# One 512-column product of the high weights with both halves of the activation, in place of two 256-column products

## The chip, the cores and the metric

The kernel runs on one core of a Trainium2 chip. Times are device microseconds of that core; lower is better. TensorE is called PE here, VectorE DVE, ScalarE ACT and GpSimd POOL, as in the profile.

## What is computed

The reference runs two transformer blocks over 256 tokens of width 1024 in float32. The first block has two layers, each a mixer followed by a gated feed forward of inner width 2816; the second has one layer more with 16 meta tokens, a mixer, a feed forward with a small convolution, and a final norm. What the change touches is this part of the first block, for both of its layers:

```
def swiglu(u, w_gate, w_up, w_down):
    return (silu(u @ w_gate) * (u @ w_up)) @ w_down

u = rms_norm(h, g_ffn[layer])
h = h + swiglu(u, w_gate[layer], w_up[layer], w_down[layer])
```

and the last product of the second block, `stream = stream + (silu(a) * b_) @ ffn_down[l]`.

## The kernel before

**Split products.** Every float32 operand is split in two float32r parts: `hi` is the value rounded, `lo` is the value less `hi`. A product is then three matmuls summed in PSUM: hi by hi, the stationary operand's hi by the moving one's lo, and its lo by the moving one's hi. In `product` these are three lines, which the trace calls L560, L561 and L565; in the feed forwards the weights are stationary and the activation (`u_hi`, `u_lo` or `a_hi`, `a_lo`) moves. The line numbers of the trace and the operands' names beside them follow the instruction that a record was put down to, so a row's names may be those of its neighbour among the three.

**Units.** Weights come in units of 256 output columns (`UC`), for the feed forward over all 1024 input rows, 128x2048 elements in SBUF. SyncE loads a unit into one of four `raw` buffers; ACT rounds it into `w_hi` (L376, in `split_hi`); DVE subtracts to give `w_lo` (L392, in `split_lo`); PE then does 2 tiles x 8 row blocks x 3 matmuls = 48 matmuls of 256 tokens each (`two_tiles`). ACT and DVE split unit u+2 at the step in which PE's results of unit u are handled (`AHEAD` is 2), and the rings of `w_hi` and `w_lo` have four buffers.

**Order.** There is no planner: each engine runs its own list of units in the order of `Phase.steps`, five turns of four units and two more in the feed forward (`ph_ffn0`, `ph_ffn1`, 22 units, of which gate units have even k and up units odd k), and waits on semaphores that count. In `ffn_act` and `ffn_dve` a step is: split unit u+2; then handle unit u. A gate unit is scaled by the root (`scaled`, shown as L871) on DVE and goes through Silu on ACT (L950); an up unit is multiplied by the gate on DVE (L978), rounded to `a_hi` on ACT (L953) and subtracted to `a_lo` on DVE (L957). At the start, units 2, 3 and 4 are split before unit 0 is handled, the squares' sum is finished by PE in the middle of unit 2 (`late_sums`), and ACT takes the root, loads the table of Silu (L946) and only then comes to unit 0.

**Down projections.** `ph_down0` and `ph_down1` (and `ph_down2` of the second block) have 16 units, four to a group of 256 output columns; their row blocks are 6, 6, 5 and 5 (`DOWN_KT`), so a unit has 36 or 30 matmuls. When a group is done, DVE scales it and adds it to `h` (L837, L842), ACT and DVE make the next activations from it, and ACT takes squares. When the first group's activations stand, POOL adds a table that the next mixer needs (L1218).

**halved.** In a few places the last matmul of a unit's first tile is issued as two matmuls of 128 columns each (L555): in the fourth unit of each turn of a feed forward and the second unit of its first turn, and in three of each eight units of a down projection.

PSUM has 8 banks of 512 float32; a unit's two tiles have a bank each and use 256 columns of it, and four such pairs of banks take turns. PE may write a pair again once `pair_read` of it has been raised.

## Time and profile before

| | us |
|---|---|
| median of 3 runs | 1103.77 |
| lowest and highest run | 1102.12, 1105.26 |
| the profiled execution (its span) | 1101.6 |
| PE busy in the span | 1075.1 (98%) |
| DVE busy | 755.7 (69%) |
| ACT busy | 576.8 (52%) |

The profiled execution has no time of its own beside its span, from the first instruction to the last; it lies 2.2 us under the median of the runs. PE's busy time counts a matmul from its start to its modelled end, 0.28 us for 256 columns, and these overlap: the distance between two starts is what a matmul costs in a stream, and that is read from the timeline.

### The profile page before, as it was taken

The numbers are of one execution on the slowest core, as the hardware profiler recorded it, in microseconds if no ns is written. First come the engines' busy times: TensorE is split into PE (matmuls) and PEld (weight loads), VectorE is DVE, ScalarE is ACT, GpSimd is POOL, SyncE is SP. The second block draws the span as 40 slices with busy tenths as digits, with TensorE's granted clock in tenths as the row PEclk, the third lists the DMA queues.
The fourth block names the chain that finished last, engine by engine and source line by source line (L and its number), as shares of the span: only waits on it lengthen the run. The fifth ranks groups of instructions, "written<-read, shape, count | busy, mean of one in ns | idle before, by whom it ended". The sixth has DMA issues, their size and how long they took to land.

```text
span 1101.6 us, 22324 instructions
## 1 busy us (share of the span) xinstructions
PE 1075.1 (98%) x8816; PEld 1051.7 (95%) x8816; DVE 755.7 (69%) x1233; ACT 576.8 (52%) x851; POOL 220.3 (20%) x202
## 2 busy tenths in 40 slices
PE   7998999999999999999999999999999999999997
PEld 6997999999999999999999899999899989999997
DVE  6777565655767675756555769997987667887652
ACT  5667564444554564544444544446668355655542
POOL 1431030000231110300000267785450000000000
PEclk9999999999999999999999989999999999999999
DMA  8734366657675433666556544454334545554451
GB/s 271 216 106 151 97 193 196 197 164 217 217 241 162 148 121 114 188 195 192 157 187 196 167 142 131 149 174 130 111 118 160 168 139 165 194 182 151 157 183 39
DMA packets 187942, 181.36 MB, mean 165 GB/s; under 512 B 17952, under 2 KB 186285, under 8 KB 187868
## 3 DMA queue, kind: packets, MB, share of 16 engines
q1 hardware_dynamic: 187323, 178.23, 51.2%
q0 software_dynamic: 544, 2.10, 0.7%
q8 instruction: 51, 0.84, 0.3%
q14 instruction: 24, 0.19, 0.1%
HBM read 179.27 MB, written 1.05 MB: 164 GB/s over the span
## 4 chain that ended last, share of the span: by engine, by line
PE 90%; DVE 4%; ACT 3%; issue 1%; DMA 1%; SPq 0%; DVEq 0%; ACTq 0%
PE ps L560 27%; PE ps L561 27%; PE ps L565 26%; DVE w_lo L392 2%; ACT w_hi L376 1%; DMA raw<-in_ev_w_in 1%; PE ps L2169 1%; PE ps L1985 1%; PE ps L2107 1%; PE ps L1992 1%; PE ps L555 1%; PE ps L2176 1%; PE ps L2005 0%; PE ps L2004 0%; PE ps L1826 0%
## 5 line engine op out<-in xcount | busy, mean ns | idle before, releaser
L392 DVE TENSOR_TENSOR w_lo<-raw,w_hi 128x2048 fp32r<-128x2048 f32 (+3 forms) x157 | 333.7, 2139 | 136.1 <-ACT w_hi L376 136.0
L376 ACT ACTIVATE w_hi<-raw 128x2048 fp32r<-128x2048 f32 (+3 forms) x182 | 316.3, 1753 | 32.2 <-PE ps L565 21.6
L560 PE MATMUL ps<-u_hi,w_hi 128*128 128x256 f32 x944 | 264.6, 280 | 3.1 <-DVE w_lo L2347 2.2
L561 PE MATMUL ps<-u_lo,w_hi 128*128 128x256 f32 x944 | 261.5, 277 | 0.0
L565 PE MATMUL ps<-u_hi,w_lo 128*128 128x256 f32 x932 | 258.1, 277 | 0.0
L560 PE MATMUL ps<-m_hi,w_hi 128*128 128x258 f32 (+2 forms) x792 | 231.4, 292 | 3.7 <-DVE m_lo L522 2.5
L561 PE MATMUL ps<-m_lo,w_hi 128*128 128x258 f32 (+2 forms) x792 | 226.2, 286 | 0.0
L565 PE MATMUL ps<-m_hi,w_lo 128*128 128x258 f32 (+2 forms) x786 | 224.6, 286 | 0.0
L560 PEld LDWEIGHTS ps<-u_hi,w_hi 128*128 128x128 f32 x944 | 177.6, 188 | 4.1 <-DVE w_lo L2347 2.6
L561 PEld LDWEIGHTS ps<-u_lo,w_hi 128*128 128x128 f32 x944 | 177.4, 188 | 0.2
L565 PEld LDWEIGHTS ps<-u_hi,w_lo 128*128 128x128 f32 x932 | 175.3, 188 | 0.0
L560 PEld LDWEIGHTS ps<-m_hi,w_hi 128*128 128x128 f32 x792 | 152.1, 192 | 5.7 <-issue 4.8
L561 PEld LDWEIGHTS ps<-m_lo,w_hi 128*128 128x128 f32 x792 | 151.9, 192 | 0.6
L565 PEld LDWEIGHTS ps<-m_hi,w_lo 128*128 128x128 f32 x786 | 150.7, 192 | 0.0
L560 PE MATMUL ps<-a_hi,w_hi 128*128 128x256 f32 x528 | 147.3, 279 | 0.7 <-DVE w_lo L392 0.7
L561 PE MATMUL ps<-a_lo,w_hi 128*128 128x256 f32 x528 | 145.8, 276 | 0.0
L565 PE MATMUL ps<-a_hi,w_lo 128*128 128x256 f32 x511 | 141.2, 276 | 0.0
L404 POOL TENSOR_TENSOR w_lo<-raw,w_hi 128x512 fp32r<-128x512 f32 (+1 forms) x100 | 126.1, 1294 | 68.0 <-ACT w_hi L376 61.2
L479 POOL TENSOR_TENSOR work<-work 128x512 f32<-128x512 f32 (+2 forms) x15 | 30.7, 2044 | 523.3 <-ACT work L893 279.2
L560 PEld LDWEIGHTS ps<-a_hi,w_hi 128*128 128x128 f32 x528 | 99.2, 188 | 1.1 <-DVE w_lo L392 1.1
L561 PEld LDWEIGHTS ps<-a_lo,w_hi 128*128 128x128 f32 x528 | 99.2, 188 | 0.0
L565 PEld LDWEIGHTS ps<-a_hi,w_lo 128*128 128x128 f32 x511 | 95.9, 188 | 0.0
(369 smaller groups left out, 1704.2 us busy)
## 6 DMA issues: line engine op xcount, KB each, us to landing
raw<-in_w_in SPq DMA_DIRECT2D x24, 1024.0 KB, 5.4
raw<-in_w_gate SPq DMA_DIRECT2D x22, 1024.0 KB, 5.3
raw<-in_w_up SPq DMA_DIRECT2D x22, 1024.0 KB, 5.4
raw<-in_ffn_up SPq DMA_DIRECT2D x22, 1024.0 KB, 5.1
raw<-in_w_down SPq DMA_DIRECT2D x16, 768.0 KB, 4.9
raw<-in_od_w_qkv SPq DMA_DIRECT2D x12, 1024.0 KB, 5.3
raw<-in_w_down SPq DMA_DIRECT2D x16, 640.0 KB, 4.3
raw<-in_ev_w_in SPq DMA_DIRECT2D x7, 1024.0 KB, 10.2
```

What stands on the lines that cost most here:

```text
L376: nc.scalar.activation(w_hi[t % RING][:, 0:n], raw[t % RAW][:, 0:n], ACT.Copy).then_inc(hi_done, 1)
L392: nc.vector.tensor_tensor(w_lo[t % RING][:, 0:n], raw[t % RAW][:, 0:n], w_hi[t % RING][:, 0:n].bitcast(F32), ALU.subtract).then_inc(lo_don ...
L404: a = nc.gpsimd.tensor_tensor(w_lo[t % RING][:, cols], raw[t % RAW][:, cols], w_hi[t % RING][:, cols].bitcast(F32), ALU.subtract)
L479: nc.gpsimd.tensor_tensor(first, first, paired(work)[:, j, :, 0:n], ALU.add).then_inc(sem("sq_folded"), 1)
L555: mm = nc.tensor.matmul(out_ap[:, cols], a_l, b_h[:, cols], start=False, stop=stop and cols.start > 0)
L560: nc.tensor.matmul(out_ap, a_h, b_h, start=start and n == 0, stop=False)
L561: nc.tensor.matmul(out_ap, a_h, b_l, start=False, stop=False)
L565: mm = nc.tensor.matmul(out_ap, a_l, b_h, start=False, stop=stop and last)
L1985: nc.tensor.matmul(ck_bank(n)[:, P:CK_W], q_pad_c[:, n % 4, P:T1], k_c[:, n // 2, :], start=True, stop=True)\
L1992: mm = nc.tensor.transpose(ps[:, 5, at:at + P], p3[:, n % 2, at:at + P], ident)
L2107: nc.tensor.matmul(dsa_bank(n)[:, lo:hi], q_d[:, n, 2 + b * P:2 + (b + 1) * P], dsa_keys(k_d[:, n // 4, :], b), start=True, stop=False)
L2169: nc.tensor.matmul(rot_bank(r), rot, raw_ap, start=True, stop=True).then_inc(sem("rot_done"), 1)
```

## The change

The hi and lo halves of the first block's activation `u` and of the feed forward's activation `a` are laid in one tensor each, so that one access reads both halves of a row block. The high weights are multiplied by both in one 512-column matmul that fills a whole bank: hi by hi in the first half of it, hi by lo in the second; the low weights are added to the second half in a 256-column matmul. So a row block has two matmuls in place of three, and a tile's result is the sum of two halves of a bank. ACT copies the second half to SBUF and DVE adds the first when it is read. It is done in `ph_ffn0` and `ph_ffn1`, and in the first three of the four groups of all three down projections; the fourth group stays as it was. The half-width matmuls (L555) are gone from the phases that are changed. `ph_down0` and `ph_down1` are no longer a loop (`peel=1`), and so split every unit at its own width; in the loop the last two splits of each turn had the width 2048 of a unit of the next phase.

```diff
-    ph_down0 = Phase(plan, 16, 8, group=4, widths=DOWN_WIDTHS)
+    ph_down0 = Phase(plan, 16, 8, group=4, widths=DOWN_WIDTHS, peel=1)
...
+    def wide_tile(bank, s, nk, col, both, x0=0, start=True, stop=True):
+        hi, lo = pw(w_hi[s], nk, UC), pw(w_lo[s], nk, UC)
+        cols = slice(col, col + P)
+        for kt in range(nk):
+            nc.tensor.matmul(ps[:, bank, :], hi[:, kt, cols], both[:, :, x0 + kt, :], start=start and kt == 0, stop=False)
+            mm = nc.tensor.matmul(ps[:, bank, T1:2 * T1], lo[:, kt, cols], both[:, 0, x0 + kt, :], start=False,
+                                  stop=stop and kt == nk - 1)
+        return mm
...
 def down_unit(name, ph, i, k):
         for t in range(2):
-            mm = feature_tile(ps[:, 2 * p + t, 0:T1], s, nk, UC, t * P, lambda kt: a_hi[:, kt, :],
-                              lambda kt: a_lo[:, kt, :], x0=k0, start=k % 4 == 0, stop=k % 4 == 3,
-                              halved=t == 0 and (k == 1 or k % 4 == 3))
+            if i * ph.groups + k // 4 < D // UC - 1:
+                mm = wide_tile(2 * p + t, s, nk, t * P, a_both, x0=k0, start=first, stop=last)
+            else:
+                mm = feature_tile(ps[:, 2 * p + t, 0:T1], s, nk, UC, t * P, lambda kt: a_hi[:, kt, :], lambda kt: a_lo[:, kt, :],
+                                  x0=k0, start=first, stop=last)
...
+    def down_ap(ph, j):
+        return paired(work)[:, j, :, META:T2] if ph is ph_down1 else paired(work)[:, j, :, 0:T1]
+    def rest_ap(p):
+        return ps[:, 2 * p:2 * p + 2, T1:2 * T1]
...
 def residual_dve(ph, cols, group=1, late=None, roots=None):
+                if wide:
+                    nc.vector.wait_ge(sem("down_rest"), DOWNS.index(ph) * (D // UC - 1) + j + 1)
+                    nc.vector.tensor_tensor(product_ap, pair_ap(p, n), product_ap, ALU.add).then_inc(sem("down_summed"), 1)
+                    nc.vector.wait_ge(sem("down_summed"), DOWNS.index(ph) * (D // UC - 1) + j + 1)
                 if roots is not None:
-                    for t in range(2):
-                        out_ap = ps[:, 2 * p + t, 0:n]
-                        nc.vector.tensor_tensor(out_ap, out_ap, roots, ALU.mult).then_inc(sem("down_scaled"), 1)
+                    scaled(product_ap, product_ap).then_inc(sem("down_scaled"), 1)
...
 def residual_act(ph, cols, group=1, late=None):
+                if ph in DOWNS and j < D // UC - 1:
+                    nc.scalar.wait_ge(unit_done, ph.unit(i, k) + 1)
+                    nc.scalar.activation(down_ap(ph, j), rest_ap(ph.pair(k)), ACT.Copy).then_inc(sem("down_rest"), 1)
...
 def ffn_act(name, ph):
+            nc.scalar.wait_ge(unit_done, ph.unit(i, k) + 1)
             if k % 2 == 0:
-                nc.scalar.wait_ge(pair_read[p], ph.used_before(i, k) + 1)
+                nc.scalar.wait_ge(sem("ffn_up"), j + (FFN[name] + 1))
+                nc.scalar.activation(act_g[:, s], rest_ap(p), ACT.Copy).then_inc(sem("gate_rest"), 1)
+                nc.scalar.wait_ge(sem("ffn_gate"), j + (FFN[name] + 1))
                 nc.scalar.activation(act_g[:, s], act_g[:, s], ACT.Silu).then_inc(sem("silu_done"), 1)
             else:
-                nc.scalar.wait_ge(pair_read[p], ph.used_before(i, k) + 1)
+                nc.scalar.wait_ge(sem("ffn_lo"), j + (FFN[name] + 1))
+                nc.scalar.activation(act_a[:, s], rest_ap(p), ACT.Copy).then_inc(sem("up_rest"), 1)
+                nc.scalar.wait_ge(sem("ffn_up"), j + (FFN[name] + 3))
                 nc.scalar.activation(paired(a_hi)[:, j], act_a[:, s], ACT.Copy).then_inc(sem("ffn_hi"), 1)
...
 def ffn_dve(name, ph):
-                scaled(act_g[:, s], pair_ap(p, T1)).then_inc(pair_read[p], 1)
+                nc.vector.wait_ge(sem("gate_rest"), j + (FFN[name] + 1))
+                nc.vector.tensor_tensor(act_g[:, s], pair_ap(p, T1), act_g[:, s], ALU.add).then_inc(pair_read[p], 1)
+                nc.vector.wait_ge(pair_read[p], ph.used_before(i, k) + 1)
+                scaled(act_g[:, s], act_g[:, s]).then_inc(sem("ffn_gate"), 1)
                 continue
+            nc.vector.wait_ge(sem("up_rest"), j + (FFN[name] + 1))
+            nc.vector.tensor_tensor(act_a[:, s], pair_ap(p, T1), act_a[:, s], ALU.add).then_inc(pair_read[p], 1)
+            nc.vector.wait_ge(pair_read[p], ph.used_before(i, k) + 1)
             nc.vector.wait_ge(sem("silu_done"), j + (FFN[name] + 1))
-            nc.vector.wait_ge(sem("ffn_lo"), j + (FFN[name] + 1))
-            nc.vector.tensor_tensor(act_a[:, s], pair_ap(p, T1), act_g[:, s], ALU.mult)\
-                .then_inc(pair_read[p], 1)
+            nc.vector.tensor_tensor(act_a[:, s], act_a[:, s], act_g[:, s], ALU.mult).then_inc(sem("ffn_up"), 1)
```

Where the program puts these instructions shows in each engine's list. On ACT, in the loop over the turns of `ph_ffn0`, the stretch from the end of one split to the handling of the next unit reads so before (L950 is Silu of a gate unit, L953 the rounding of an up unit, in square brackets the semaphores waited for):

```order
L949 REGISTER_ALU
L950 ACTIVATE acts<-acts 128x512 [waits pair_read0]
L368 REGISTER_ALU
L95 REGISTER_ALU [waits raw_landed0]
L376 ACTIVATE w_hi<-raw 128x2048 [waits unit_done]
L953 ISA [waits pair_read1]
L953 ACTIVATE a_hi<-acts 128x512
```

and so after the change, where L998 and L1003 are the copies out of PSUM, L1000 is Silu and L1005 the rounding:

```order
L995 REGISTER_ALU
L997 ISA [waits unit_done]
L998 ACTIVATE acts<-ps 128x512 [waits ffn_up]
L1000 ACTIVATE acts<-acts 128x512 [waits ffn_gate]
L372 REGISTER_ALU
L95 REGISTER_ALU [waits raw_landed0]
L380 ACTIVATE w_hi<-raw 128x2048 [waits unit_done]
L995 REGISTER_ALU
L1003 ACTIVATE acts<-ps 128x512 [waits ffn_lo,unit_done]
L1004 REGISTER_ALU
L1005 ISA [waits ffn_up]
L1005 ACTIVATE a_both<-acts 128x512
```

A copy has come between the split and each of the two operations, and it waits for PE alone (`unit_done`); Silu and the rounding still stand behind what DVE gives, and the next split (L380) behind Silu. On DVE, the same stretch of the loop before (L871 scales a gate unit, L978 multiplies an up unit, L957 makes `a_lo`):

```order
L392 TENSOR_TENSOR w_lo<-raw,w_hi 128x2048 [waits hi_done]
L969 REGISTER_ALU
L871 TENSOR_TENSOR acts<-ps,rstd 128x512 [waits unit_done]
L384 REGISTER_ALU
L392 TENSOR_TENSOR w_lo<-raw,w_hi 128x2048 [waits hi_done]
L969 REGISTER_ALU
L976 ISA [waits unit_done]
L978 TENSOR_TENSOR acts<-ps,acts 128x512 [waits ffn_lo,silu_done]
L957 ISA [waits ffn_hi]
L957 TENSOR_TENSOR a_lo<-acts,a_hi 128x512
```

and after (L1026 and L1032 are the additions of the two halves, L916 scales, L1035 multiplies):

```order
L396 TENSOR_TENSOR w_lo<-raw,w_hi 128x2048 [waits hi_done]
L1021 REGISTER_ALU
L1025 ISA [waits unit_done]
L1026 TENSOR_TENSOR acts<-ps,acts 128x512 [waits gate_rest]
L1027 REGISTER_ALU
L916 TENSOR_TENSOR acts<-acts,rstd 128x512 [waits pair_read0]
L388 REGISTER_ALU
L396 TENSOR_TENSOR w_lo<-raw,w_hi 128x2048 [waits hi_done]
L1021 REGISTER_ALU
L1032 TENSOR_TENSOR acts<-ps,acts 128x512 [waits up_rest,unit_done]
L1035 TENSOR_TENSOR acts<-acts 128x512 [waits silu_done,pair_read1]
```

An addition now stands behind each split (L396), and the operation that ACT waits for comes after it, with a wait of its own for the addition.

## Rows read from the trace of the kernel before

**Rows 1.** The page: the span, PE, and the chain that ended last by engine.

```profile
span 1101.6 us, 22324 instructions
...
PE 1075.1 (98%) x8816; PEld 1051.7 (95%) x8816; DVE 755.7 (69%) x1233; ACT 576.8 (52%) x851; POOL 220.3 (20%) x202
...
PE 90%; DVE 4%; ACT 3%; issue 1%; DMA 1%; SPq 0%; DVEq 0%; ACTq 0%
```

**Rows 2.** Busy time by stretch, both feed forwards, in the order that the heading row gives.

```profile
core 0: us, PE busy (x) PEld busy (x) DVE busy (x) ACT busy (x) POOL busy (x), PEclk, DMA share, GB/s
159.50:258.00 98.50, 98.50 (x871) 98.50 (x870) 59.47 (x46) 43.09 (x36) 0.00 (x0) 1.00 0.56 176
461.50:560.00 98.50, 98.50 (x871) 98.50 (x870) 59.50 (x46) 43.08 (x36) 0.00 (x0) 1.00 0.56 176
```

**Rows 3.** Waits of all engines, 159 to 250 us: total, times, longest.

```profile
DVE w_lo L392 <- ACT w_hi L376: 30.6, 17, 2.5
ACT a_hi L953 <- DVE acts L978: 27.4, 9, 3.1
ACT acts L950 <- DVE acts L871: 23.7, 8, 3.0
```

**Rows 4.** Timeline of ACT, one turn of the first feed forward: start, length, idle before.

```profile
184.71 1.91 ACT L376 ACTIVATE w_hi<-raw 128x2048 fp32r<-128x2048 f32 x1
189.58 0.64 ACT L950 ACTIVATE acts<-acts 128x512 f32<-128x512 f32 x1 [2.96 <-DVE acts L871]
190.12 1.91 ACT L376 ACTIVATE w_hi<-raw 128x2048 fp32r<-128x2048 f32 x1
195.08 0.63 ACT L953 ACTIVATE a_hi<-acts 128x512 f32 x1 [3.06 <-DVE acts L978]
195.62 1.90 ACT L376 ACTIVATE w_hi<-raw 128x2048 fp32r<-128x2048 f32 x1
```

**Rows 5.** Timeline of DVE, the same stretch.

```profile
186.65 2.29 DVE L392 TENSOR_TENSOR w_lo<-raw,w_hi 128x2048 fp32r<-128x2048 f32 x1 [1.00 <-ACT w_hi L376]
188.86 0.69 DVE L871 TENSOR_TENSOR acts<-ps,rstd 128x512 f32<-128x512 f32 x1
...
194.27 0.68 DVE L978 TENSOR_TENSOR acts<-ps,acts 128x512 f32<-128x512 f32 x1
```

**Rows 6.** Timeline of ACT and DVE together, start of the first feed forward.

```profile
152.23 1.28 ACT L946 ACT_TABLE_LOAD   x1
...
157.50 1.90 ACT L376 ACTIVATE w_hi<-raw 128x2048 fp32r<-128x2048 f32 x1
...
159.43 2.29 DVE L392 TENSOR_TENSOR w_lo<-raw,w_hi 128x2048 fp32r<-128x2048 f32 x1 [2.50 <-ACT w_hi L376]
```

**Rows 7.** Timeline of PE, steady stretch: 19 steps from first to last.

```profile
179.77 0.28 PE L560 MATMUL ps<-u_hi,w_hi 128*128 128x256 f32 x1
...
181.93 0.28 PE L561 MATMUL ps<-u_lo,w_hi 128*128 128x256 f32 x1
```

**Rows 8.** Timeline of PE, after the sums in unit 2: 4 steps.

```profile
151.32 0.28 PE L565 MATMUL ps<-u_hi,w_lo 128*128 128x256 f32 x1
...
151.79 0.28 PE L560 MATMUL ps<-u_hi,w_hi 128*128 128x256 f32 x1
```

**Rows 9.** Timeline of PE, a product in two half widths.

```profile
156.62 0.34 PE L555 MATMUL ps<-u_hi,w_lo 128*128 128x128 f32 x2
...
156.97 0.28 PE L561 MATMUL ps<-u_lo,w_hi 128*128 128x256 f32 x1
```

**Rows 10.** Timeline of PE, 512-column products.

```profile
92.59 0.40 PE L560 MATMUL ps<-w_hi,lat_hi 128*128 128x512 f32 x1
92.82 0.40 PE L561 MATMUL ps<-w_lo,lat_hi 128*128 128x512 f32 x1
93.06 0.39 PE L565 MATMUL ps<-w_hi,lat_lo 128*128 128x512 f32 x1
```

**Rows 11.** Timeline of POOL, first down projection.

```profile
276.63 4.06 POOL L1218 TENSOR_TENSOR bias_h<-bias_h,const 128x1792 f32<-128x1792 f32 x1 [14.01 <-DVE u_lo L866]
```

**Rows 12.** Timeline of PE, the same time.

```profile
282.09 0.38 PE L560 MATMUL ps<-a_hi,w_hi 128*128 128x256 f32 x1 [0.54 <-DVE w_lo L392]
```

More of the change, by code:

```diff
@@ L234, in build @@
     with ExitStack() as s:
-        a_hi = sb("a_hi", [P, FT, T1], F32R, scope=s)
-        a_lo = sb("a_lo", [P, FT, T1], F32R, scope=s)
+        a_both = sb("a_both", [P, 2, FT, T1], F32R, scope=s)
+        a_hi, a_lo = a_both[:, 0], a_both[:, 1]
         acts = sb("acts", [P, KT, T1], scope=s)
@@ L323, in build @@
     ph_ffn1 = Phase(plan, 2 * DFF // UC, 4, first=1)
-    ph_down1 = Phase(plan, 16, 8, group=4, widths=DOWN_WIDTHS)
+    ph_down1 = Phase(plan, 16, 8, group=4, widths=DOWN_WIDTHS, peel=1)
     MIX_UNITS = [("cg", 0), ("cv", 0), ("ki", 0), ("qi", 0), ("qi", 1), ("cg", 1), ("cv", 1), ("kp", 0), ("q", 0),
@@ L621, in down_unit, with wide_unit @@
             nc.tensor.wait_ge(sem("ffn_lo"), 2 + FFN[name] + (k0 + nk + 1) // 2)
+        first, last = k % 4 == 0, k % 4 == 3
         for t in range(2):
-            mm = feature_tile(ps[:, 2 * p + t, 0:T1], s, nk, UC, t * P, lambda kt: a_hi[:, kt, :],
-                              lambda kt: a_lo[:, kt, :], x0=k0, start=k % 4 == 0, stop=k % 4 == 3,
-                              halved=t == 0 and (k == 1 or k % 4 == 3))
-        mm.then_inc(unit_done, 1)
+            if i * ph.groups + k // 4 < D // UC - 1:
[3 more added lines that the diff above has]
+                                  x0=k0, start=first, stop=last)
+        mm.then_inc(unit_done, 1)
+    def wide_unit(ph, i, k, ready=None, between=None):
+        s, p = begin_unit(ph, i, k)
+        if ready is None:
+            wide_tile(2 * p, s, KT, 0, u_both)
+            if between is not None:
+                between()
+            mm = wide_tile(2 * p + 1, s, KT, P, u_both)
+        else:
+            hi, lo = pw(w_hi[s], KT, UC), pw(w_lo[s], KT, UC)
+            for kt in range(KT):
+                nc.tensor.wait_ge(sem("xl_done"), split_at[ready] + kt + 1)
+                for t in range(2):
+                    cols = slice(t * P, (t + 1) * P)
+                    nc.tensor.matmul(ps[:, 2 * p + t, :], hi[:, kt, cols], u_both[:, :, kt, :], start=kt == 0, stop=False)
+                    mm = nc.tensor.matmul(ps[:, 2 * p + t, T1:2 * T1], lo[:, kt, cols], u_both[:, 0, kt, :], start=False,
+                                          stop=kt == KT - 1)
+        mm.then_inc(unit_done, 1)
+    def down_ap(ph, j):
+        return paired(work)[:, j, :, META:T2] if ph is ph_down1 else paired(work)[:, j, :, 0:T1]
+    def rest_ap(p):
+        return ps[:, 2 * p:2 * p + 2, T1:2 * T1]
     def pair_ap(p, n):
@@ L833, in residual_dve @@
                 nc.vector.wait_ge(unit_done, ph.unit(i, k) + 1)
+                wide = ph in DOWNS and j < D // UC - 1
+                product_ap = down_ap(ph, j) if wide else pair_ap(p, n)
+                down = D // UC * DOWNS.index(ph) + j if ph in DOWNS else None
+                if wide:
+                    nc.vector.wait_ge(sem("down_rest"), DOWNS.index(ph) * (D // UC - 1) + j + 1)
+                    nc.vector.tensor_tensor(product_ap, pair_ap(p, n), product_ap, ALU.add).then_inc(sem("down_summed"), 1)
+                    nc.vector.wait_ge(sem("down_summed"), DOWNS.index(ph) * (D // UC - 1) + j + 1)
                 if roots is not None:
-                    for t in range(2):
-                        out_ap = ps[:, 2 * p + t, 0:n]
-                        nc.vector.tensor_tensor(out_ap, out_ap, roots, ALU.mult).then_inc(sem("down_scaled"), 1)
+                    scaled(product_ap, product_ap).then_inc(sem("down_scaled"), 1)
+                    nc.vector.wait_ge(sem("down_scaled"), down + 1)
                 for t in range(2):
-                    if roots is not None:
-                        nc.vector.wait_ge(sem("down_scaled"), KT * DOWNS.index(ph) + j * 2 + (t + 1))
                     hv = paired(h)[:, j, t, cols]
-                    nc.vector.tensor_tensor(hv, hv, ps[:, 2 * p + t, 0:n], ALU.add)\
-                        .then_inc(pair_read[p] if t else sem("half_added"), 1)
+                    nc.vector.tensor_tensor(hv, hv, product_ap[:, t, :], ALU.add).then_inc(pair_read[p] if t else sem("half_added"), 1)
                 if late is not None:
@@ L986, in ffn_pe @@
                 nc.tensor.wait_ge(sem("ln_done"), norm_at[name][0] + 1)
-            two_tiles(ph, i, k, n, u_h(n), u_l(n), name if k == 0 else None,
-                      (lambda: late_sums(name)) if late and k == 2 else None,
-                      k == (3 if name in LATE else 1) or late and k == 1)
+            if name in LATE:
+                wide_unit(ph, i, k, name if k == 0 else None, (lambda: late_sums(name)) if late and k == 2 else None)
+            else:
+                two_tiles(ph, i, k, n, u_h(n), u_l(n), name if k == 0 else None, halved=k == 1)
     def down_pe(name, ph):
```

11 lines of the change are left out of this document (8 added, 3 removed).

## The prediction

> **What bounds the kernel now.** I read the page first. PE is busy for 1075.1 of 1101.6 us and nine tenths of the chain that ended last are its matmuls [rows 1], so the reader may think that only PE counts. The windows say the same of both feed forwards: PE full, clock 1.00, DVE at 60% and ACT at 44% [rows 2]. Shares of busy time hide how the idle rest is spent, so I read the waits next. From 159 to 250 us DVE waited 30.6 us for ACT's `w_hi`, 17 times, and ACT waited 27.4 and 23.7 us for DVE's two results, 9 and 8 times [rows 3]. Nobody waited for PE or for a transfer. ACT and DVE wait for each other, in turns: they form a ring, and the question is how long one turn of it is.
>
> The timelines give it. ACT starts a split at 184.71, the next at 190.12 and the next at 195.62, 5.41 and 5.50 apart, 5.455 in the mean [rows 4]. The links of the first: `w_hi` to `w_lo` 1.94 (184.71 to 186.65), `w_lo` to the scaling 2.21 (to 188.86), scaling to Silu 0.72 (to 189.58), Silu to the next split 0.54 (to 190.12); together 5.41 [rows 4, 5]. None of them has slack.
>
> PE's side: 19 steps of a 256-column matmul took 181.93 - 179.77 = 2.16 us, 0.1137 each [rows 7], and a unit has 48, 5.46 us. A product in two half widths costs more: two products there take 156.97 - 156.62 = 0.35, where two steps are 0.23, so 0.12 more [rows 9]; once in four units, 0.03. PE needs 5.49 per unit. So PE and the ring are level within 0.04 us: PE is full, and the ring is full too. The page shows the first and not the second.
>
> How far the ring is ahead: the `w_lo` for unit 5 ended at 159.43 + 2.29 = 161.72 [rows 6]. The half widths at 156.62 are the end of the first tile of unit 3, so its second tile starts at 156.8, unit 4 at 156.8 + 24 x 0.1137 = 159.5 and unit 5 at 165.0. The lead is 3.3 us, all that a longer ring can eat before PE waits.
>
> **What the change costs on PE.** A row block had three 256-column products, 3 x 0.1137 = 0.341. It now has one of 512 and one of 256. The trace has products of 512 float32r columns: their starts at 92.59, 92.82 and 93.06 are 0.235 apart [rows 10]. There is a slower state of the stream too: after the float32 sums 4 steps took 151.79 - 151.32 = 0.47, 0.118 each, and the steps are 0.1137 again behind a pair of half widths [rows 8, 9]. 0.235 is twice 0.118, and twice 0.1137 is 0.227. A 512-column product so far costs what its columns cost, not less. I price the row block at 0.235 + 0.113 = 0.348, 0.007 more than before. The bounds: above, 0.235 + 0.118 = 0.353. Below: the clock of these stretches is 1.00 [rows 2], the 2.4 GHz level, at which 256 columns are 0.1067; if the 0.007 over that belonged to a product's start and not to its columns, 512 columns would take 0.220 and the row block 0.334, 0.007 less than before. I take 0.348, since it comes from products of this width.
>
> The Trainium skill ("TensorE: Matmul & The Clock Gate", Back-to-back issue gap) has a gap of N/2.4 + 2.5 ns at full clock, 216 ns for 512 columns and 109 for 256. By it and this trace's 114 for the second product the row block would be 330 ns, 11 less than before. This case's rows are above the rule for both widths, 113.7 and 235.
>
> Row blocks that change: 2 x 22 x 16 = 704 in the feed forwards and 3 x 3 x 44 = 396 in the down projections, 1100. Where PE sets the end they cost 7 ns each; where the ring does, nothing, as a PE unit of 16 x 0.348 = 5.57 is still under the ring below.
>
> **What it costs in the ring.** By the order of instructions, a gate unit's step is now: split, copy of the second half (ACT), addition (DVE), scaling (DVE), Silu (ACT), next split. The copy waits only for PE's unit, done long before, and DVE is then in `w_lo` for 2.2 us; a copy of 128x512 is like Silu's 0.64 [rows 4], so it is hidden there. In the first units, where no split runs beside it, it isn't. The addition is not hidden: it stands behind `w_lo`, and the scaling waits for it. It reads PSUM and SBUF and writes 128x512, as L978 does in 0.68 [rows 5]; with the 0.03 that a waiting instruction starts after its releaser (188.86 + 0.69 to 189.58) it is 0.72. The gate step is 5.41 + 0.72 = 6.13. For an up unit it is 5.50 + 0.72 = 6.22, and the multiplication now has two waits behind a running operation, with a register value between: L953 starts 0.13 after L978's end (194.27 + 0.68 to 195.08) where L950 starts 0.03 after L871's [rows 4, 5], so I add 0.10: 6.32. Bounds: 0 and 0.2. Mean 6.22, against PE's 5.49: 0.73 per unit, and PE waits for `w_lo` in each.
>
> What is late next is each following split, and with it the loads and the end of the feed forward. Step by step, for one feed forward:
>
> - Start. ACT leaves the table load at 153.51 [rows 6]. Unit 0: copy 0.67, addition 0.72, and the scaling 0.71, which was done under the table load. Unit 1: the copy starts when Silu is issued, 0.54 + 0.67 - 0.72 + 0.72 = 1.21. Unit 2: its copy lies under the making of `a_lo`, 0.72. Sum 4.0. The split for unit 5 moves from 157.50 to 161.5 and its `w_lo` ends at 165.8; PE wanted it at 165.0. PE waits 0.8.
> - Units 5 to 21: 16 x 0.73 = 11.7. Running sum 12.5.
> - Down projection, second and third unit: their splits are the tail of the ring while PE's units get shorter, 12 and 12 row blocks. The second: addition, scaling, Silu, then 1536 columns; I make it 0.7. The third stands behind unit 21's rounding and a table load of 1.28 as in [rows 6]: addition 0.72, multiplication 0.82, rounding, load, a split of 1280; 2.0 us late. In the second layer some small work on ACT stands there too, 1.3 more. Running sum 15.2 and 16.5.
> - First group read: copy 0.67 and addition 0.72 ahead of the scaling. In the first layer the same place has POOL's 4.06 us operation over DVE's next `w_lo`, and PE waited 0.54 for it [rows 11, 12]; the stall grows by 1.4. The other groups have over 2 us of lead there, and it costs nothing. 16.6 and 16.5.
> - PE-bound stretch: units 0 to 2 and ten units of the down projection, some 150 row blocks x 0.007 = 1.0, less six pairs of half widths x 0.12 = 0.7. 16.9 and 16.8.
> - The third down projection has no ring before it: 132 x 0.007 - 6 x 0.12 = 0.2.
>
> Sum 16.9 + 16.8 + 0.2 = 33.9. Loop overhead and the exact widths that `peel` gives (1536 for 2048 twice a layer, on ACT and DVE) lie under PE's 15 us per group and are costed at nothing; if that cover were gone they would give back 1 us a layer. The profiled 1101.6 becomes 1135.5, and as it lies 2.2 us under the median of the runs, 1103.8 becomes **1138**.
>
> **The rivals.**
>
> Ring hidden, PE alone, slower or level (6%). If the additions found room (DVE does idle 30.6 / 17 = 1.8 us a unit [rows 3], but while it waits for `w_hi`, after the addition in its order), only PE's price would count: 1100 x 0.007 - 30 x 0.12 = +4.1, 1108; at 0.353 it is +9.6, 1113.
>
> PE gains (4%), the other sign. If the start of a product carries all that a step costs over its columns, the row block is at my lower bound of 0.334: 1100 x 0.007 + 30 x 0.12 = 11.3 less, 1092.5. For it speaks only that three products become two; against it are the three 512-column starts. It decides only if the ring's turn gets below PE's unit, which would then be 16 x 0.334 = 5.34: the ring is 5.455 already without any addition, so an addition must cost less than nothing there. By the page of the Trainium skill named above (TensorE: Matmul & The Clock Gate, Back-to-back issue gap) it would be 1100 x 0.011 + 3.6 = 15.7 less, 1088.
>
> Waits dearer than I think (5%): if each of the two new waits, in gate units too, cost 0.2, the ring's turn is 6.5 and 2 x 17 x 0.25 = 8.5 more is lost: 1147 and above.
>
> **How the numbers follow.** The forecast, ring as the bound, has 85%. Inside it, the low end has no extra wait for the up units (-0.1 in each of 16 or so, -1.7) and row blocks at 0.334, which count only in the 430 outside the ring (2 x 150 + 132, x 0.014 = -6.0): 1130, and 1128 with the 1.6 us by which single runs differ from their median. The high end has 0.2 for the waits (+1.7), 0.353 on PE (430 x 0.005 = +2.2), the same 1.6, and 3 for the start of the down projections, the part that I know least: 1147. The range 1128 to 1147 leaves out the rivals and a little of either tail. 0.3% of this kernel, 3.3 us, is about what a measurement can tell from no change. Faster 4%, within it 2%, slower 94%.
>
> **What the profile after would show.** PE in both feed forwards with idle time of some 0.7 us before each unit, released by DVE's `w_lo`, and its busy share in these windows near 90%; splits on ACT 6.1 and 6.3 us apart; additions and copies of 0.6 to 0.7 us; waits of ACT for DVE longer by 0.7 each; 512-column products 0.235 apart from the next start. I am wrong if splits are still 5.5 apart, if the copy stands in the ring's path, or if PE has no idle time ahead of units.

## The result and the profile after

The changed kernel takes **1140.95 us** (median of 4 runs, 1139.02 to 1142.26) against 1103.49 us for the kernel before on the same chip: a ratio of **1.0336, 95% interval 1.0319 to 1.0354**. It is slower by 37 us. The forecast was 1138 (1128 to 1147). The profiled execution has a span of 1137.2 us, 35.6 over that of before [rows 1].

The page of the changed kernel: the span, busy time by engine, and the chain that ended last by engine.

```profile
span 1137.2 us, 19954 instructions
...
PE 1097.3 (96%) x7687; PEld 1012.5 (89%) x7687; DVE 789.1 (69%) x1278; ACT 601.1 (53%) x904; POOL 220.8 (19%) x202
...
PE 75%; DVE 10%; ACT 8%; issue 5%; ACTq 0%; DMA 0%; DVEq 0%; SPq 0%
```

The chain tells it: PE's part fell from 90% [rows 1] to 75%, and DVE, ACT and the issue between them went from 8% to 23%. The busy shares alone (96, 69, 53) look almost as before.

Where the time went is read stage by stage. Both kernels are cut at the same seven places, where PE ends a unit: up to the first feed forward; first feed forward with its down projection; (the part between, 113.1 us before and 112.9 after, left out); second feed forward with its down projection; the beginning of the second block; (the rest of it, 371.2 and 371.3, left out); third down projection. Columns as in [rows 2]; the second number of a row is its length. The changed kernel:

```profile
0.00:132.90 132.90, 120.83 (x916) 114.06 (x917) 88.76 (x170) 80.58 (x157) 31.07 (x55) 0.97 0.57 170
132.90:338.60 205.70, 198.03 (x1155) 170.06 (x1154) 135.43 (x126) 103.30 (x119) 19.91 (x9) 1.00 0.58 180
...
451.50:658.50 207.00, 199.52 (x1153) 171.27 (x1152) 131.50 (x122) 104.07 (x123) 15.77 (x7) 0.99 0.53 165
658.50:692.60 34.10, 32.06 (x236) 30.57 (x235) 23.78 (x48) 17.12 (x29) 20.16 (x19) 0.95 0.51 157
...
1063.90:1128.50 64.60, 64.56 (x417) 57.97 (x415) 31.19 (x35) 25.41 (x28) 2.60 (x2) 1.00 0.38 123
```

The kernel before:

```profile
0.00:131.20 131.20, 118.46 (x916) 111.49 (x917) 89.02 (x170) 80.64 (x157) 30.60 (x55) 1.00 0.58 173
131.20:319.60 188.40, 187.86 (x1651) 187.55 (x1650) 119.64 (x104) 91.86 (x94) 19.92 (x9) 1.00 0.63 199
...
432.70:620.80 188.10, 187.84 (x1650) 187.57 (x1649) 115.64 (x100) 92.78 (x98) 15.78 (x7) 1.00 0.59 185
620.80:658.40 37.60, 35.42 (x237) 33.77 (x236) 23.80 (x49) 17.13 (x30) 20.12 (x19) 0.86 0.41 126
...
1029.60:1092.90 63.30, 63.09 (x554) 62.70 (x552) 29.27 (x32) 23.85 (x25) 2.60 (x2) 1.00 0.39 126
```

The three changed stages grew by 17.3, 18.9 and 1.3, together 37.5. The other four sum to -1.9, and that is the granted clock: 0.97 against 1.00 ahead of the change (+1.7), 0.95 against 0.86 in the beginning of the second block (-3.5). The second feed forward has 0.99 after the change, a stretch at the 1.2 GHz level just behind a stall of PE's; I put about 1.5 of its 18.9 there, an estimate from its five row blocks, which start 0.64 apart and not 0.353. PE's busy time in the first feed forward's stage grew by 10.2 (187.9 to 198.0), its idle time by 7.1 (0.5 to 7.7).

Inside the first feed forward, the waits of all engines from 159 to 250 us (of before [rows 3]):

```profile
ACT a_both L1005 <- DVE acts L1035: 24.6, 8, 3.3
DVE w_lo L396 <- ACT w_hi L380: 24.4, 14, 2.5
ACT acts L1000 <- DVE acts L916: 24.0, 8, 3.2
...
PE ps L577 <- DVE w_lo L396: 3.0, 11, 0.5
```

ACT and DVE wait for each other as before, some 3 us at a time. New is the last row: PE, which waited for nobody, waits before nearly every unit for `w_lo`, 0.2 to 0.3 us as the profile counts it, from the modelled end of the last matmul.

ACT through one turn (of before [rows 4]) and DVE in the same stretch ([rows 5]):

```profile
188.30 1.90 ACT L380 ACTIVATE w_hi<-raw 128x2048 fp32r<-128x2048 f32 x1
190.11 0.58 ACT L1003 ACTIVATE acts<-ps 128x512 f32<-128x512 f32 x1
193.98 0.63 ACT L1005 ACTIVATE a_both<-acts 128x512 f32 x1 [3.30 <-DVE acts L1035]
194.52 1.90 ACT L380 ACTIVATE w_hi<-raw 128x2048 fp32r<-128x2048 f32 x1
...
200.65 1.90 ACT L380 ACTIVATE w_hi<-raw 128x2048 fp32r<-128x2048 f32 x1
```

```profile
190.24 2.29 DVE L396 TENSOR_TENSOR w_lo<-raw,w_hi 128x2048 fp32r<-128x2048 f32 x1 [2.50 <-ACT w_hi L380]
192.44 0.68 DVE L1032 TENSOR_TENSOR acts<-ps,acts 128x512 f32<-128x512 f32 x1
193.16 0.69 DVE L1035 TENSOR_TENSOR acts<-acts 128x512 f32<-128x512 f32 x1
```

Splits start 6.22 (188.30 to 194.52) and 6.13 (to 200.65) apart, where they were 5.50 and 5.41: each link is as before, plus one, the addition, 192.44 to 193.16 = 0.72. The copy (190.11) starts and ends while DVE is in `w_lo` (190.24 to 192.53), and the idle time of ACT behind it is 3.30 where it was 3.06 [rows 4].

PE inside a unit, a row block of one 512- and one 256-column product:

```profile
182.33 0.28 PE L578 MATMUL ps<-u_split,w_lo 128*128 128x256 f32 x1
182.44 0.40 PE L577 MATMUL ps<-u_split,w_hi 128*128 128x512 f32 x1
182.68 0.28 PE L578 MATMUL ps<-u_split,w_lo 128*128 128x256 f32 x1
...
183.39 0.28 PE L578 MATMUL ps<-u_split,w_lo 128*128 128x256 f32 x1
```

Three row blocks from 182.33 to 183.39 are 0.353 each, where three products of 256 took 0.341: the wide product 0.235, the narrow one 0.118. A unit of 16 is 5.65.

### The profile page after: what moved, and what is told of

The parts are those of the page before. It is cut to its first block, busy times and chain, and to the rows that moved or that the text cites. A ratio compares the mean times of both kernels' runs of the same rounds, so it can differ in the third digit from the quotient of the medians.

```text
span 1137.2 us, 19954 instructions
## 1 busy us (share of the span) xinstructions
PE 1097.3 (96%) x7687; PEld 1012.5 (89%) x7687; DVE 789.1 (69%) x1278; ACT 601.1 (53%) x904; POOL 220.8 (19%) x202
## 4 chain that ended last, share of the span: by engine, by line
PE 75%; DVE 10%; ACT 8%; issue 5%; ACTq 0%; DMA 0%; DVEq 0%; SPq 0%
PE ps L564 16%; PE ps L565 16%; PE ps L569 16%; PE ps L577 10%; ACT w_hi L380 5%; PE ps L578 5%; DVE w_lo L396 3%; PE ps L659 2%; PE ps L660 1%; DVE acts L1035 1%; DVE acts L1032 1%; DVE acts L916 1%; DVE acts L1026 1%; PE ps L2042 1%; PE ps L2226 1%
## 5 line engine op out<-in xcount | busy, mean ns | idle before, releaser
L396 DVE TENSOR_TENSOR w_lo<-raw,w_hi 128x2048 fp32r<-128x2048 f32 (+3 forms) x157 | 330.6, 2122 | 128.4 <-ACT w_hi L380 128.2
L380 ACT ACTIVATE w_hi<-raw 128x2048 fp32r<-128x2048 f32 (+3 forms) x182 | 314.0, 1743 | 23.2 <-DMA raw<-in_ev_w_in 8.9
L577 PE MATMUL ps<-u_split,w_hi 128*128 128x512 f32 x512 | 185.1, 403 | 7.0 <-DVE w_lo L396 6.9
L577 PE MATMUL ps<-a_both,w_hi 128*128 128x512 f32 x396 | 142.7, 403 | 5.6 <-DVE w_lo L396 5.5
L578 PE MATMUL ps<-u_split,w_lo 128*128 128x256 f32 x512 | 143.8, 281 | 0.0
L577 PEld LDWEIGHTS ps<-u_split,w_hi 128*128 128x128 f32 x512 | 96.2, 188 | 37.8 <-DVE w_lo L396 14.1
L578 PE MATMUL ps<-a_both,w_lo 128*128 128x256 f32 x396 | 111.9, 282 | 0.0
L577 PEld LDWEIGHTS ps<-a_both,w_hi 128*128 128x128 f32 x396 | 75.2, 190 | 26.0 <-DVE w_lo L396 7.5
L578 PEld LDWEIGHTS ps<-u_split,w_lo 128*128 128x128 f32 x512 | 96.1, 188 | 0.1
L2684 DVE SCALAR_TENSOR_TENSOR ps<-cin,conv_w,ps 128x256 f32<-128x256 f32 x224 | 92.5, 478 | 0.0
L564 PE MATMUL ps<-o_hi,w_hi 128*128 128x256 f32 (+1 forms) x256 | 73.8, 288 | 3.4 <-DVE o_lo L2506 2.8
L578 PEld LDWEIGHTS ps<-a_both,w_lo 128*128 128x128 f32 x396 | 75.1, 190 | 0.0
## 6 DMA issues: line engine op xcount, KB each, us to landing
raw<-in_ev_w_in SPq DMA_DIRECT2D x7, 1024.0 KB, 10.2
```

The source lines that it names most:

```text
L380: nc.scalar.activation(w_hi[t % RING][:, 0:n], raw[t % RAW][:, 0:n], ACT.Copy).then_inc(hi_done, 1)
L396: nc.vector.tensor_tensor(w_lo[t % RING][:, 0:n], raw[t % RAW][:, 0:n], w_hi[t % RING][:, 0:n].bitcast(F32), ALU.subtract).then_inc(lo_don ...
L564: nc.tensor.matmul(out_ap, a_h, b_h, start=start and n == 0, stop=False)
L577: nc.tensor.matmul(ps[:, bank, :], hi[:, kt, cols], both[:, :, x0 + kt, :], start=start and kt == 0, stop=False)
L578: mm = nc.tensor.matmul(ps[:, bank, T1:2 * T1], lo[:, kt, cols], both[:, 0, x0 + kt, :], start=False, stop=stop and kt == nk - 1)
L2684: nc.vector.scalar_tensor_tensor(out=ends if w == taps else own, in0=cin[:, tile, w + META:w + T2], scalar=conv_w[:, tile, w:w + 1], in1=e ...
```

## The experiments

The theory: two costs, of which the larger one decides where it is the larger. (1) The addition, 0.72 a unit, stands in the ACT-DVE ring of the feed forwards and makes it 6.17 in the mean. (2) A row block costs PE 0.012 more. Rivals: PE's products are the whole cost; or copies and group reads are. All ratios are to the kernel before, run beside them.

| kernel | median us | ratio (95% interval) |
|---|---|---|
| the change | 1140.95 | 1.0336 (1.0319 to 1.0354) |
| 1 change, final step one unit later | 1116.34 | 1.0118 (1.0100 to 1.0136) |
| 2 new products alone | 1113.58 | 1.0089 (1.0069 to 1.0109) |
| 3 old products, one more DVE operation | 1130.71 | 1.0248 (1.0227 to 1.0269) |
| 4 as 1, with half widths | 1118.46 | 1.0134 (1.0109 to 1.0159) |
| 5 down projections alone | 1109.56 | 1.0040 (1.0025 to 1.0056) |
| 6 as 1, wide product cut in two | 1101.61 | 0.9972 (0.9962 to 0.9982) |
| 7 before, one half-width pair per layer | 1100.38 | 0.9967 (0.9956 to 0.9978) |
| 8 as 7, final step one unit later | 1100.90 | 0.9967 (0.9955 to 0.9980) |
| 9 change, wide product cut in two | 1135.52 | 1.0290 (1.0251 to 1.0330) |
| 10 change without the copies | 1133.80 | 1.0262 (1.0245 to 1.0280) |
| 11 feed forwards alone | 1135.23 | 1.0281 (1.0264 to 1.0298) |
| 12 before, no half-width pair | 1111.78 | 1.0068 (1.0051 to 1.0084) |

**1. The ring opened.** ScalarE's Silu or rounding of a unit, and VectorE's `a_lo`, come one unit later; no operation is left out.

```
 ffn_act, each unit:
                 split_hi(ph, i, k)
+            ffn_final(name, <the unit before>)     # wait for DVE's result; Silu or rounding
             nc.scalar.wait_ge(unit_done, ph.unit(i, k) + 1)
             nc.scalar.activation(..., rest_ap(p), ACT.Copy)
-            wait for DVE's result of this unit; Silu or rounding
 ffn_dve: ffn_lo of the unit before, behind split_lo
```

> The changed kernel with its ring opened: in both feed forwards ScalarE makes the Silu or the rounding of a unit one unit later, behind the next split, and VectorE makes a_lo one unit later, behind the next w_lo. Every addition and every copy is still there, the products are the same. Ring theory: VectorE's results no longer stand between one split and the next, so the two engines are back to their own work (about 4.0 us a unit for VectorE), PE sets the pace with 5.65 a unit (16 row blocks of 0.353), and the time falls to before plus 1100 row blocks x 0.012 less 30 pairs of half widths x 0.12, plus some 3 at the starts of the down projections: 1103.5 + 9.9 + 3 = 1116 (1111 to 1121); w_hi splits 5.65 apart. Rival, the products on PE or its waits for something else are the cost: nothing changes, 1141.

Measured 1116.3: 24.6 of the 37 us are gone, with every copy and addition still there. ACT's timeline shows why, one unit of it:

```profile
185.86 1.91 ACT L380 ACTIVATE w_hi<-raw 128x2048 fp32r<-128x2048 f32 x1
187.66 0.62 ACT L991 ACTIVATE a_both<-acts 128x512 f32 x1
191.09 0.60 ACT L1011 ACTIVATE acts<-ps 128x512 f32<-128x512 f32 x1 [2.81 <-PE ps L660]
191.59 1.91 ACT L380 ACTIVATE w_hi<-raw 128x2048 fp32r<-128x2048 f32 x1
```

ACT now waits for PE (2.81) and not for DVE; its splits are 5.57 to 5.73 apart, 5.65 in the mean, PE's unit. The larger part of the cost is the ring, shown.

**2. The new products alone**, with ScalarE and VectorE as before.

```
-  copies of rest_ap(p), additions of the two halves, their waits
   wide_tile, wide_unit, down_unit as changed
```

> The changed kernel with the 512-column products alone: no copy and no addition, ScalarE and VectorE work as before the change; the second half of each product (hi by lo and lo by hi) is made and never read, so the output leaves these two terms out. Ring theory: ring of 5.46, PE unit of 5.65, PE sets the pace, 1103.5 + 1100 x 0.012 - 30 x 0.12 = 1113.4 (1110 to 1117). Rival, the cost is in PE's products: 1141. If the 512-column products gained anything, it would be below 1103.5.

Measured 1113.6, as the ring theory had it. PE never waits for the splits of the feed forwards and still loses 9.9 us: the second cost, 1100 row blocks of 0.012 less the 30 pairs. The rival "PE's products are the whole cost" falls, and so does "512 columns gain".

**3. The other half: old products, one more operation in DVE's order.**

```
+                scaled(act_g[:, s], pair_ap(p, T1)).then_inc(sem("extra_gate"), 1)
+                nc.vector.wait_ge(sem("extra_gate"), j + (FFN[name] + 1))
                 scaled(act_g[:, s], pair_ap(p, T1)).then_inc(pair_read[p], 1)
 (and the multiplication of the up unit likewise)
```

> The kernel before with one more VectorE operation of 128x512 in each unit of both feed forwards: the scaling of a gate unit and the multiplication of an up unit are made twice, one behind the other with a wait between them. Products, copies and down projections are those of before. Ring theory: splits 6.15 to 6.25 apart, PE waits some 0.7 a unit for w_lo from unit 6 on; 17 x 0.7 less the rest of the lead, and 1 to 2 at the start of each down projection: 1103.5 + 2 x 12.5 = 1128 (1122 to 1134). Rival, VectorE has 1.8 us idle in each unit and hides the operation: 1103.5, the same.

Measured 1130.7, +27 (25 expected), with splits 6.13 and 6.22 apart, the changed kernel's figures to the hundredth. VectorE is busy 69% in it, and its idle 1.8 us a unit hides nothing.

**4. Half widths into the wide stream.** In the kernel before, a pair of half widths stood where the faster steps (0.1137) began [rows 8, 9]; the change keeps such pairs only in the third feed forward. Were they what the wide stream lacks?

```
+            if halved and kt == nk - 1:
+                return halves(ps[:, bank, T1:2 * T1], lo[:, kt, cols], both[:, 0, x0 + kt, :], stop)
```

> The first of these kernels (final step one unit later) and the pairs of half widths put back at the places where the kernel before has them, now as two 128-column products of the last low-weight product of a tile. If the pair brings back the faster steps (0.1137 for 256 columns) and 512 columns follow them (0.227), the row block is 0.341, the unit 5.46 + 0.03, and the time is 1103.5 + about 3 = 1106 (1103 to 1110). If 512 columns keep the slower steps (0.118 and 0.235) whatever stands before them, it is the first kernel's time plus 30 x 0.12 = 3.6.

Measured 1118.5, 2.1 over the first kernel: its second case, a little cheaper (0.10 a pair in the feed forwards). PE around one pair:

```profile
182.71 0.33 PE L559 MATMUL ps<-u_split,w_lo 128*128 128x128 f32 x2
182.88 0.44 PE L577 MATMUL ps<-u_split,w_hi 128*128 128x512 f32 x1
...
183.27 0.39 PE L577 MATMUL ps<-u_split,w_hi 128*128 128x512 f32 x1
```

The first row block behind the pair takes 0.39 (182.88 to 183.27), and two blocks later the stream is at 0.235 and 0.118 again.

**5. The down projections alone.**

```
   down_unit, residual_act, residual_dve as changed
-  ffn_act, ffn_dve, ffn_pe of the change (those of before stand)
```

> The change in the three down projections alone: 512-column products, copy and addition at the nine changed group reads, no half widths there; both feed forwards as before the change. Theory (outside the feed forwards only PE's row blocks count, reads are hidden under 15 us of PE's work): 396 x 0.012 - 18 x 0.12 = +2.6, and 1.4 where the first group of the first layer is read: 1103.5 + 4.0 = 1107.5 (1106 to 1110). Rival, the copy and addition of the group reads are a notable part of the 37 us: above 1112.

Measured 1109.6 beside 1104.7 for the kernel before: +4.4 by the ratio, 4.0 expected. The copies and additions of the group reads lie under PE's work but for the first of the first layer, where PE waits 1.26 and not 0.54 [rows 12]. The trace also shows what a wide product does to a stream in the faster steps: the feed forward ends at 0.113, the first wide product starts at 261.30, and from 261.64 on the row blocks are 0.353.

**6. The wide product cut in two**, all else as in the first kernel, one half-width pair at each of two places in each of the two changed feed forwards and none elsewhere.

```
-            nc.tensor.matmul(ps[:, bank, :], hi[:, kt, cols], both[:, :, x0 + kt, :], ...)
+            nc.tensor.matmul(ps[:, bank, 0:T1], hi[:, kt, cols], both[:, 0, x0 + kt, :], ...)
+            nc.tensor.matmul(ps[:, bank, T1:2 * T1], hi[:, kt, cols], both[:, 1, x0 + kt, :], ...)
```

> The kernel with the final step one unit later, its 512-column product cut in two of 256 columns with the same weights into the same two halves of the bank; copies and additions stay; one pair of half widths at the start of each of the two feed forwards (units 1 and 3), none elsewhere. It tells the width of the product from all else that the change does. If 512 columns in one product are what holds the row block at 0.353, it is 0.341 here: 1116.3 - 1100 x 0.012 + 4 x 0.12 = 1103.6 (1101 to 1107). If the added terms' place in the bank, or the missing half widths, hold it there, it stays at 1116.

Measured 1101.6, ratio 0.9972: faster than the kernel before, though it has every copy and addition; part of that is its fewer half widths (kernel 7 has the old products, one pair a layer and 1100.4). The PE timeline, row blocks of three:

```profile
182.41 0.28 PE L577 MATMUL ps<-u_split,w_hi 128*128 128x256 f32 x1
...
182.75 0.28 PE L577 MATMUL ps<-u_split,w_hi 128*128 128x256 f32 x1
```

A row block is 0.34 (182.41 to 182.75). Three products, with a few half widths, beat two: the second cost is not the layout, the copies or the additions. The kernel differs from the first in the half widths too; kernel 4 shows that these alone give the wide stream nothing. The cut alone does not give the faster steps either. Its own trace has a stretch at the slower ones, with narrow products only, in the second layer from 570.14 to the end of the down projection:

```profile
570.60 0.28 PE L577 MATMUL ps<-a_both,w_hi 128*128 128x256 f32 x1
...
571.66 0.28 PE L577 MATMUL ps<-a_both,w_hi 128*128 128x256 f32 x1
```

Three row blocks take 1.06 us, 0.353 each, just what one wide and one narrow product cost. So the wide product is not dearer than its columns at the slower steps; what it costs is the faster steps, which the stream with it does not reach.

**7 and 8. Fewer half widths in the kernel before**, and then the opened ring too. They came out of reading the steps on both sides of each of its 35 pairs.

```
-                      k == (3 if name in LATE else 1) or late and k == 1)
+                      late and k == 3)
 (none in down_unit)
```

> The kernel before with a pair of half widths only in unit 3 of the first turn of each of the two feed forwards, behind the float32 sums, and nowhere else. In its trace only there the step was 0.118 ahead of the pair and 0.113 behind it; at the other 33 places the step was the same on both sides and the pair costs 0.118. If the faster steps stay by themselves: 33 x 0.118 = 3.9 less, 1099.7 (1098.5 to 1101). If they fall back to 0.118 without a pair now and then, up to 2200 steps x 0.005 = 11 more.

> The former kernel with the final step of a unit (Silu or rounding, and a_lo) one unit later, as in the first experiment, here with the old products. Ring theory: with its ring at 5.46 and PE at 5.46 a unit the ring of before costs next to nothing while it runs; opening it gives back at most the stalls at the start of the down projections, 0 to 2 in all: 1098 to 1100. Rival, the ring holds PE in the kernel before too: 1096 or less.

Measured 1100.4 and 1100.9, both 0.9967: 0.33% faster than before, the fastest versions here. The saving follows from 33 x 0.118. Opening the ring of before gives nothing that can be measured (1100.9 against 1100.4): a ring level with PE costs nothing.

**9. The cut with the ring left closed.** It asks whether the two costs add or whether the larger hides the smaller.

> The changed kernel with its ring as it is (additions, copies, final step in the same unit), and the 512-column product cut in two of 256 columns, with one pair of half widths at the start of each of the two feed forwards. With the ring open the same cut was worth 1116.3 - 1101.6 = 14.7. Ring theory: where the ring of 6.17 sets the pace, a PE unit of 5.46 in place of 5.65 is worth nothing; left are the down projections (396 x 0.012 = 4.8) and the few units before PE begins to wait: 1141 - 5 to 7 = 1135 (1133 to 1137). Rival, the two costs simply add, as 24.6 and 9.9 nearly did: 1141 - 14.7 = 1126.

Measured 1135.5 (1.0290). With the ring closed the cut gives 0.0046 of 1104 us, 5 us; with the ring open it gave 0.0146, 16 us. The waits of PE for `w_lo` in the whole changed kernel, and in this one:

```profile
PE ps L577 <- DVE w_lo L396: 12.4, 29, 2.6
```

```profile
PE ps L577 <- DVE w_lo L396: 17.5, 31, 2.8
```

PE waits 5.1 us more. The splits stay 6.13 and 6.22 apart, and from the end of unit 5 to that of unit 21 the first layer takes 98.77 where the changed kernel takes 98.70. So the ring hides PE's cost there. Kernels 2 and 3 alone sum to 0.0337, which is the whole change's 0.0336 and looks as if the costs added; that is chance. Kernel 3 lacks the copies, which cost some 7 us more (kernel 10), and about as much of kernel 2's cost is hidden behind the ring.

**10. No copies.**

```
-                nc.scalar.activation(act_g[:, s], rest_ap(p), ACT.Copy).then_inc(sem("gate_rest"), 1)
 the addition reads rstd in place of the copied half
```

> The changed kernel without the copies of the second half in the two feed forwards; the addition stays in its place and length, but adds the row of roots from SBUF instead, so the output leaves the added terms out and has a wrong one in. Theory (a copy lies under w_lo once the ring runs): splits stay 6.12 and 6.22 apart, and only the first units, where no split covers the copy, gain 0.67 + 0.5 a layer: 1141 - 2.4 = 1138.5 (1137 to 1140). Rival, copies are in the ring too (0.57 each): splits 5.6 apart and about 1141 - 2 x 17 x 0.5 = 1124.

The splits are 6.12 and 6.22 apart: a copy is hidden once the ring runs. But it measured 1133.8 and not 1138.5, so the copies cost 7 us somewhere. The start of the first feed forward tells where. ACT in the changed kernel, then without copies (of before [rows 6]):

```profile
154.31 1.28 ACT L994 ACT_TABLE_LOAD   x1
155.60 0.60 ACT L998 ACTIVATE acts<-ps 128x512 f32<-128x512 f32 x1
157.78 0.63 ACT L1000 ACTIVATE acts<-acts 128x512 f32<-128x512 f32 x1 [1.58 <-DVE acts L916]
158.32 0.58 ACT L1003 ACTIVATE acts<-ps 128x512 f32<-128x512 f32 x1
...
163.71 1.90 ACT L380 ACTIVATE w_hi<-raw 128x2048 fp32r<-128x2048 f32 x1
```

```profile
155.05 1.28 ACT L994 ACT_TABLE_LOAD   x1
156.58 0.63 ACT L997 ACTIVATE acts<-acts 128x512 f32<-128x512 f32 x1 [0.24 <-DVE acts L916]
...
161.29 1.90 ACT L380 ACTIVATE w_hi<-raw 128x2048 fp32r<-128x2048 f32 x1
```

From the end of the table load to the split: 3.99 before, 8.12 with the change, 4.96 without copies. The copies are 3.2 of the 4.1, in each layer: without them DVE does its additions under the table load and beside Silu; with them it can't begin one until ACT has come round. PE then waits 19 times for `w_lo` and not 29.

**11. The feed forwards alone.**

> The change in the two feed forwards alone, the three down projections with the products, half widths and reads of before. The down projections alone were 4.9 over the kernel before. If the two parts do not meet, this is 1141 - 4.9 = 1136 (1134 to 1138). If the late start of the down projections comes from their own new operations, it is lower, 1132.

Measured 1135.2 (1.0281). With 5, the two parts sum to 0.0321 of 0.0336: they don't meet. The late start of the down projections belongs to the feed forward's tail.

**12. The kernel before without any half widths.**

> The kernel before without any pair of half widths (the one at unit 3 of the first turn taken out too). If PE's stream stays in the slower steps once float32 sums have put it there, the steps are 0.118 from 151 us to the end of the down projection in both layers, 2 x some 1400 steps x 0.0047 = 13 more than with the one pair: 1100.4 + 13 = 1113.5 (1110 to 1116), the time of the 512-column products alone. If the stream comes back by itself, 1100.

Measured 1111.8, 11.4 over kernel 7 (13 expected; the change to the faster steps by itself, below, is about 1.3 of the gap). PE in kernel 7 at its one pair, then the same steps in this one:

```profile
155.96 0.34 PE L555 MATMUL ps<-u_hi,w_lo 128*128 128x128 f32 x2
...
157.11 0.28 PE L565 MATMUL ps<-u_hi,w_lo 128*128 128x256 f32 x1
...
158.47 0.28 PE L565 MATMUL ps<-u_hi,w_lo 128*128 128x256 f32 x1
```

```profile
157.03 0.28 PE L565 MATMUL ps<-u_hi,w_lo 128*128 128x256 f32 x1
...
158.44 0.28 PE L565 MATMUL ps<-u_hi,w_lo 128*128 128x256 f32 x1
```

12 steps take 1.36 us in the one and 1.41 in the other, 0.113 and 0.118. One pair per layer is worth 5.7 us in the mean; the other 33 cost 0.118 each.

A pair is not the only thing that brings the faster steps back. In the first layer of this kernel, without any pair, the stream left the slower steps behind a stall in the seventh unit of the down projection:

```profile
287.56 0.39 PE L560 MATMUL ps<-a_hi,w_hi 128*128 128x256 f32 x1 [0.22 <-DVE w_lo L392]
...
288.02 0.28 PE L560 MATMUL ps<-a_hi,w_hi 128*128 128x256 f32 x1
...
289.38 0.28 PE L560 MATMUL ps<-a_hi,w_hi 128*128 128x256 f32 x1
```

From 288.02 to 289.38, again 12 steps, it is 1.36 us. A break can do the reverse as well: the slower stretch of kernel 6 begins behind a matmul that came late (570.14), and in kernel 3 the stream goes from 0.113 to 0.118 at PE's wait at 190.19. Which way a break turns it, no run here shows. In the second layer of this kernel, where PE has no such stall, the slower steps last to the end of the down projection.

Kernels 2 and 12 side by side (1.0089 and 1.0068) name the second cost: without half widths the old three products cost nearly what the new two do. The change loses the faster steps twice, by leaving the half widths out and by the wide product, which ends these steps by itself (kernel 5) and does not take them up behind a pair (kernel 4).

## Why the prediction was right, and where its sizes were off

- **Ring full, PE full.** Right. Kernel 3 shows that no idle time of DVE takes the addition in, kernel 8 that the closed ring costs nothing as long as it is no longer than PE's unit.
- **The ring's new length.** Gate units 6.13 forecast, 6.12 measured; up units 6.32 forecast, 6.22 measured. The 0.10 for a second wait isn't there: the rounding starts 0.13 behind the multiplication (193.16 + 0.69 to 193.98) as it did before, and the addition adds its 0.72 and no more. What PE loses per unit, forecast at 0.7, is 6.17 - 5.65 = 0.52. Two of the signs named for the profile missed: the idle time shown before a unit is 0.2 to 0.3 and not 0.7, and PE's busy share in the first window of [rows 2] is 96% (94.37 of 98.50) and not near 90%. The rest of the 0.52 lies inside records, as a matmul's modelled end is later than the next one's start (0.28 against 0.118), and in the first row block behind a wait, which takes 0.45 and not 0.353.
- **The row block on PE: the term that was mis-sized.** I took 0.348, 0.235 + 0.113; it is 0.353, my upper bound, since the narrow product beside a wide one takes 0.118 too. For 1100 row blocks that is 5.5 us where PE sets the end, and it was where the forecast of the third down projection failed: +0.2 forecast, +1.3 measured, of which 132 x 0.012 - 6 x 0.12 is 0.9. The rest is what the forecast put at nothing: the fourth group keeps its three narrow products, but ran at 0.118 a step too and takes 0.4 to 0.5 us longer in each of the three down projections. In the feed forwards the error cost nothing from unit 5 on, by kernel 9.
- **Start of the feed forward.** 4.0 forecast for the split's delay, 4.1 measured. The sum held, its parts did not: I had 2.2 for the additions, 1.2 for the copies and 0.7 for a scaling that loses its cover; kernel 10 shows 1.0 without copies and 3.2 more with them.
- **Units 5 to 21.** 11.7 forecast; from the end of unit 5 to that of unit 21 the first layer has 98.70 against 87.55, 11.15 more.
- **Start of the down projections.** 2.7 and 4.0 forecast; PE stalls 1.61 ahead of the third unit in the first layer and 2.62 in the second, in the row below, and a spell at the lower clock follows the second. From the end of unit 21 to that of the third down unit it is 2.7 and 5.2 more than before.

PE at the third down unit of either layer:

```profile
283.17 0.50 PE L577 MATMUL ps<-a_both,w_hi 128*128 128x512 f32 x1 [1.61 <-DVE w_lo L396]
...
603.08 0.80 PE L577 MATMUL ps<-a_both,w_hi 128*128 128x512 f32 x1 [2.62 <-DVE w_lo L396]
```

- **First group read.** 1.4 more forecast for the stall behind POOL's operation; PE waits 1.23 there against 0.54 [rows 12], 0.7 more.
- **Sum.** 33.9 forecast; the changed stages grew by 37.5, and the clock elsewhere gave 1.9 back. Of the 3.6 between, the row block is 2.2 (430 x 0.005 outside the ring), the fourth groups are 1.4 and the lower clock of the second layer about 1.5; a ring forecast 1.1 too long over both layers and a first group read 0.7 too dear offset part of these. That the sum is nearer than its parts is luck.
- **The rivals.** "PE alone" fell with kernel 1, though its upper price, 1113, is kernel 2's time. "PE gains" fell with kernels 2 and 6. The Trainium skill ("TensorE: Matmul & The Clock Gate", Back-to-back issue gap) puts the gap of a product by itself at 216 ns for 512 columns and 109 for 256, which makes one wide product a little cheaper than two narrow ones, and has 131 ns for 512 columns in a sustained stream. Here it was 235 ns against 2 x 113 in the faster steps, and the runs decide: the cut, with a few half widths, was worth 16 us. "Waits dearer" fell with the splits at 6.12 and 6.22.

What stays open: why a stream with 512-column products stays at the slower steps, and what a pair of half widths, or a stall, does to one of 256. The runs show that they do, not how.

## What to carry to other kernels

When two engines hand results to each other within one step, their busy shares do not show it: follow one turn through the timeline and add the links; where that loop is the longest, an operation on it costs its full length each turn (0.72 of 0.72 here), and moving the consumer one step later takes it off the loop (24.6 us with nothing removed). Two costs in one place don't add, the longer hides the shorter, so undo the longer before judging the other: the cut product, with a few half widths, was worth 5 us behind the ring and 16 without it. Count a fusion of instructions by the distance of their starts in a stream of that width, compare it with the fastest steps that the old stream reaches, and at the start of a loop price the hidden operations again, since what hides them isn't there yet.

## What the runs showed of the hardware

- PE's stream of 256-column float32r products ran at 0.113 or at 0.118 per product, both at granted clock 1.00, and stayed in whichever it was in for over a hundred us (kernels 7 and 12). float32 sums put it into the slower one, a product issued in two half widths brought it back; 11.4 us of 1100 hang on two such pairs. A break in the stream also changed it, to the faster steps at 287.56 in kernel 12, to the slower ones at 190.19 in kernel 3.
- A 512-column float32r product took 0.235, and the 256-column one beside it 0.118, with or without half widths ahead of them (kernels 1 and 4), but for the first few row blocks behind a break. A stream at 0.113 was at these steps from its second row block with a wide product on (kernel 5).
- A pair of half widths costs 0.12 us in a stream of 256-column products and 0.10 in one with 512-column products.
